# Two softmax attentions with their steps interleaved in another order, three score banks, and all turned blocks copied by ScalarE

## What was changed

Next head's scores are issued in three groups (`scored_at`: blocks 0 to 2, 3 to 5, and the rest) rather than in one run. On TensorE pieces of the gate product, the turns and the weighings stand between the groups; the gate product is cut after three of its eight steps in the differential attention and goes whole in the MLA one. The scores use three banks instead of four and the turns banks 4 and 5 instead of 5 and 0. ScalarE copies all four turned blocks of a head (before: two, and VectorE two). On VectorE a head's filler comes ahead of the next head's maxima, and the low half of an output pair one head later. The number of matmuls, maxima, exponentials and copies is the same. Long runs of removed lines are left out of the diff; they are in the code above.

```diff
--- before.py
+++ after.py
@@ -408,7 +408,13 @@
         w_uq = wk(MLA_UQ, 3)[:, 0:3 * 384].rearrange("p (k c) -> p k c", k=3)
         w_ukv = wk(MLA_UKV)
 
-        SCORES, TURNS = (bank[0], bank[1], bank[2], bank[4]), (bank[5], bank[0])
+        SCORES, TURNS = bank[0:3], (bank[4], bank[5])
+
+        def scored_at(maps):
+
+
+            n_blocks = maps * TB
+            return range(0, 3), range(3, min(6, n_blocks)), range(min(6, n_blocks), n_blocks)
 
         def token_rows(first, t):
 
@@ -897,39 +903,48 @@
                 heads = at_["heads"]
                 mp = len(heads[0]["maps"])
 
-                def exps(h):
...
+                def exps(h, blocks):
+                    for k in blocks:
+                        e = h * mp * TB + k
+                        a, b = k // TB, k % TB
+                        col = (h % 2) * 8 + k
+                        if h >= 2 and k == 0:
+                            act.wait_ge(turned, n.turn + 4 * (h - 1))
+                        act.wait_ge(nmax_ready, n.block + e + 1)
+                        nc.scalar.activation(at_["p"](h, a)[:, b * S:(b + 1) * S], SCORES[(n.block + e) % 3][:], ACT.Exp,
+                                             bias=nmax[:, col:col + 1],
+                                             accum_out=rsum[:, col:col + 1]).then_inc(exp_ready, 1)
+
+                def copies(h, kcs):
+                    for kc in kcs:
                         t = n.turn + 4 * h + kc
                         act.wait_ge(turned, t + 1)
                         if h >= 1:
                             act.wait_ge(head_done, n.head + h)
-                        nc.scalar.activation(at_["pt"](kc)[:], TURNS[t % 2][:], ACT.Copy).then_inc(pt_ready[0], 1)
...
+                        nc.scalar.activation(at_["pt"](kc)[:], TURNS[t % 2][:], ACT.Copy).then_inc(pt_ready[t % 2], 1)
+
+                def output_high(h):
+                    act.wait_ge(head_done, n.head + h + 1)
+                    if at_["split"]:
+                        dst, src = at_["split"](h // 2)[0], bank[3][:]
+                    else:
+                        dst, src = at_["plain"](h // 2)[:, 0:S // 2], bank[3][:, 0:S // 2]
+                    nc.scalar.activation(dst, src, ACT.Copy).then_inc(o_hi_ready, 1)
+                first, middle, rest = scored_at(mp)
+                exps(0, range(mp * TB))
                 fill(fills)
                 for h in range(len(heads)):
-                    if h + 1 < len(heads):
-                        exps(h + 1)
-                    copies(h)
-                    if h + 1 < len(heads):
+                    last = h + 1 == len(heads)
+                    copies(h, (0, 1))
+                    if not last:
+                        exps(h + 1, first)
+                        exps(h + 1, middle)
+                    copies(h, (2, 3))
+                    if not last:
+                        exps(h + 1, rest)
+                    if h % 2:
+                        output_high(h)
+                    if not last:
                         fill(fills + h + 1)
                 n.block += TB * mp * len(heads)
                 n.turn += TB * len(heads)
@@ -1468,13 +1483,12 @@
                 mp = len(heads[0]["maps"])
 
                 def maxima(h):
-                    for a in range(mp):
...
+                    for k in range(mp * TB):
+                        e = h * mp * TB + k
+                        col = (h % 2) * 8 + k
+                        dve.wait_ge(score_ready, n.block + e + 1)
+                        nc.vector.tensor_reduce(nmax[:, col:col + 1], SCORES[(n.block + e) % 3][:], AX.X, ALU.max,
+                                                negate=True).then_inc(nmax_ready, 1)
 
                 def weights(h):
 
@@ -1495,31 +1509,23 @@
                             nc.vector.scalar_tensor_tensor(p, p, rinv[:, col + b:col + b + 1], p2, ALU.mult, ALU.add) \
                                 .then_inc(p_scaled, 1)
 
-                def copies(h):
...
+                def output_low(h):
+                    dve.wait_ge(o_hi_ready, n.opair + h // 2 + 1)
+                    if at_["split"]:
+                        hi, lo_ = at_["split"](h // 2)
+                        ins = nc.vector.tensor_tensor(lo_, bank[3][:], hi.bitcast(F32), ALU.subtract)
+                    else:
+                        ins = nc.vector.tensor_copy(at_["plain"](h // 2)[:, S // 2:S], bank[3][:, S // 2:S])
+                    ins.then_inc(o_ready, 1)
                 maxima(0)
-                weights(0)
-                fill(fills)
                 for h in range(len(heads)):
+                    weights(h)
+                    if h and h % 2 == 0:
+                        output_low(h - 1)
+                    fill(fills + h)
                     if h + 1 < len(heads):
                         maxima(h + 1)
-                    copies(h)
-                    if h + 1 < len(heads):
-                        weights(h + 1)
-                        fill(fills + h + 1)
+                output_low(len(heads) - 1)
                 n.block += TB * mp * len(heads)
                 n.turn += TB * len(heads)
                 n.head += len(heads)
@@ -2107,66 +2113,73 @@
                     n.item += 1
 
             def attention(at_, l, fills):
+
+
                 heads = at_["heads"]
                 mp = len(heads[0]["maps"])
-
...
+                first, middle, rest = scored_at(mp)
+                cut = 3 * (mp - 1)
+
+                def scores(h, blocks):
+                    for k in blocks:
+                        q, keys = heads[h]["maps"][k // TB]
+                        b = k % TB
+                        e = n.block + h * mp * TB + k
+                        if e >= 3:
+                            pe.wait_ge(exp_ready, e - 2)
+                        q_hi, q_lo = (part[:, b * P:(b + 1) * P] for part in q)
+                        k_hi, k_lo = keys
+                        dst = SCORES[e % 3][:]
+                        nc.tensor.matmul(dst, q_hi, k_hi, start=True, stop=False)
+                        nc.tensor.matmul(dst, q_hi, k_lo, start=False, stop=False)
+                        nc.tensor.matmul(dst, q_lo, k_hi, start=False, stop=True).then_inc(score_ready, 1)
+
+                def turn(h, kc):
+                    t = n.turn + 4 * h + kc
+                    if t >= 2:
+                        pe.wait_ge(pt_ready[t % 2], t // 2)
+                    for b in range(TB):
+                        ins = nc.tensor.transpose(TURNS[t % 2][:, b * P:(b + 1) * P],
+                                                  at_["p"](h, 0)[:, b * S + kc * P:b * S + (kc + 1) * P], ident)
+                    ins.then_inc(turned, 1)
+
+                def weigh(h, kc):
+                    t = n.turn + 4 * h + kc
+                    rows = (h % 2) * 64
+                    pe.wait_ge(pt_ready[t % 2], t // 2 + 1)
+                    ins = nc.tensor.matmul(bank[3][rows:rows + 64, :], heads[h]["v"][kc], at_["pt"](kc),
+                                           start=kc == 0, stop=kc == TB - 1)
+                    if kc == TB - 1:
+                        ins.then_inc(head_done, 1)
+                scores(0, first)
+                gate(fills, 0, 4)
+                scores(0, middle)
+                gate(fills, 4, DC)
+                scores(0, rest)
+                branch(l, fills)
+                for h in range(len(heads)):
+                    last = h + 1 == len(heads)
+                    if not last:
+                        scores(h + 1, first)
+                        if cut:
+                            gate(fills + h + 1, 0, cut)
                     pe.wait_ge(p_scaled, (n.head + h + 1) * TB)
-                    rows = (h % 2) * 64
...
+                    turn(h, 0)
+                    turn(h, 1)
+                    if not last:
+                        gate(fills + h + 1, cut, DC)
+                        scores(h + 1, middle)
                     if h == 2:
                         pe.wait_ge(o_ready, n.opair + 1)
                     for kc in range(2, TB):
-                        weigh(kc - 2)
...
+                        weigh(h, kc - 2)
+                        turn(h, kc)
                     if not last:
-                        scores(h + 1)
-                    outputs(h, None if last else fills + h + 1)
+                        scores(h + 1, rest)
+                    weigh(h, TB - 2)
+                    weigh(h, TB - 1)
+                    if not last:
+                        branch(l, fills + h + 1)
                 n.block += TB * mp * len(heads)
                 n.turn += TB * len(heads)
                 n.head += len(heads)
```

More of the change, by code:

```diff
@@ L898, in attention @@
                 mp = len(heads[0]["maps"])
-                def exps(h):
-                    if h >= 2:
-                        act.wait_ge(turned, n.turn + 4 * (h - 1))
-                    for a in range(mp):
[L904 to L910, removed]
-                def copies(h):
```

(15 more changed lines are left out.)

## What the kernel has to compute

```python
def block_softmax_attention(q, k, v, scale):          # MLA: 4 heads, q and k of 96 channels, v of 64
    s = jnp.einsum('bqhd,bkhd->bhqk', qb, k).astype(jnp.float32) * scale
    p = jax.nn.softmax(s, axis=-1)
    return jnp.einsum('bhqk,bkhd->bqhd', p.astype(v.dtype), v)

def block_diff_attention(q1, q2, k1, k2, v, lam, scale):   # 4 heads, two maps each, q and k of 32, v of 64
    s1 = jnp.einsum('bqhd,bkhd->bhqk', qb1, k1).astype(jnp.float32) * scale
    s2 = jnp.einsum('bqhd,bkhd->bhqk', qb2, k2).astype(jnp.float32) * scale
    p = jax.nn.softmax(s1, axis=-1) - lam * jax.nn.softmax(s2, axis=-1)
    return jnp.einsum('bhqk,bkhd->bqhd', p.astype(v.dtype), v)

# second_block, for each layer
for n, o_branch in enumerate((o_mla, o_fnet, o_diff, o_hgrn)):
    gate = jax.nn.sigmoid(gate_logits[..., n * D_MODEL:(n + 1) * D_MODEL])
    merged = merged + gate * (o_branch @ w_branch[l, n])
```

## Baseline

| | |
|---|---|
| Median of three runs | 3931.83 us |
| Profiled execution | 3933.5 us, span 3931.6 us |
| TensorE matmul busy | 3754.0 us (95%), 16592 instructions |
| VectorE busy | 1846.7 us (47%) |
| ScalarE busy | 1344.2 us (34%) |
| GpSimd busy | 255.5 us (6%) |
| Mean granted TensorE clock | 0.972 |
| The four attentions | first matmul of scores at 2040 us (MLA), 2180 us (differential), and again from about 3097 and 3194 us |

### One profiled run, no edit

The page is one execution under the profiler, slowest core; times in us unless marked ns, Lnnn a source line. Parts: engine busy times, 40 slices in busy tenths (PEclk is TensorE's granted clock), DMA queues, the critical chain, the costliest instruction groups (busy, mean ns, idle before and its releaser), DMA issues.

```text
span 3931.6 us, 44945 instructions
## 1 busy us (share of the span) xinstructions
PE 3754.0 (95%) x16592; PEld 2929.9 (75%) x16592; DVE 1846.7 (47%) x2437; ACT 1344.2 (34%) x2070; POOL 255.5 (6%) x154
## 2 busy tenths in 40 slices
PE   6999699999999999999989899999999989999999
PEld 5888478878887777888756577788875666777887
DVE  7743687433334554333363647433335464654333
ACT  3222332223223553232343334332234343433221
POOL 2000200000000000000010102200001010120000
PEclk8999799999999999999999899999999988999999
DMA  7843278433332212333312122333341121233332
GB/s 269 267 128 93 79 240 270 121 96 91 96 95 83 60 54 75 97 95 94 103 43 59 39 67 56 93 91 96 95 118 46 51 53 44 65 89 88 96 97 85
DMA packets 639946, 390.84 MB, mean 99 GB/s; under 512 B 17856, under 2 KB 601408, under 8 KB 638656
## 3 DMA queue, kind: packets, MB, share of 16 engines
q1 hardware_dynamic: 634432, 376.82, 32.5%
q10 hardware_dynamic: 5376, 12.14, 0.9%
HBM read 386.81 MB, written 2.10 MB: 99 GB/s over the span
## 4 chain that ended last, share of the span: by engine, by line
PE 89%; DVE 6%; issue 2%; ACT 2%; POOL 1%; DMA 0%; ACTq 0%; DVEq 0%; POOLq 0%
PE bank L1963 25%; PE bank L1964 24%; PE bank L1965 24%; PE bank L2142 2%; PE bank L2103 1%; PE bank L1978 1%; PE bank L1980 1%; PE bank L1979 1%; PE bank L2135 1%; DVE w_lo L1281 1%; DVE wb_lo L1438 1%; POOL ssum L710 1%; PE bank L2281 1%; PE bank L1989 1%; DVE work L1643 1%
## 5 line engine op out<-in xcount | busy, mean ns | idle before, releaser
L1281 DVE TENSOR_TENSOR w_lo<-stage,w_hi 128x1024 fp32r<-128x1024 f32 x564 | 695.8, 1234 | 1432.1 <-ACT w_hi L773 1431.5
L1963 PE MATMUL bank<-h_hi,w_hi 128*128 128x512 f32 x3008 | 1206.2, 401 | 36.9 <-DVE h_lo L1537 27.1
L1964 PE MATMUL bank<-h_lo,w_hi 128*128 128x512 f32 x3008 | 1181.3, 393 | 0.0
L1965 PE MATMUL bank<-h_hi,w_lo 128*128 128x512 f32 x3008 | 1181.0, 393 | 0.0
L773 ACT ACTIVATE w_hi<-stage 128x1024 fp32r<-128x1024 f32 x564 | 596.6, 1058 | 1226.4 <-PE bank L1965 1218.8
L1963 PEld LDWEIGHTS bank<-h_hi,w_hi 128*128 128x128 f32 x3008 | 572.2, 190 | 175.7 <-DVE h_lo L1537 29.5
L1964 PEld LDWEIGHTS bank<-h_lo,w_hi 128*128 128x128 f32 x3008 | 571.9, 190 | 123.2 <-issue 7.8
L1965 PEld LDWEIGHTS bank<-h_hi,w_lo 128*128 128x128 f32 x3008 | 570.8, 190 | 121.5
L1965 PE MATMUL bank<-a_hi,w_lo 128*128 128x512 f32 x1056 | 410.8, 389 | 0.0
L1963 PE MATMUL bank<-a_hi,w_hi 128*128 128x512 f32 x1056 | 410.8, 389 | 0.0
L1964 PE MATMUL bank<-a_lo,w_hi 128*128 128x512 f32 x1056 | 410.8, 389 | 0.0
(11 more groups left out here) (260 smaller groups left out, 3723.8 us busy)
## 6 DMA issues: line engine op xcount, KB each, us to landing
stage<-in_ffn_w_in SPq DMA_DIRECT2D x176, 512.0 KB, 3.9
stage<-in_w_in SPq DMA_DIRECT2D x108, 512.0 KB, 3.9
stage<-in_w_gate_up SPq DMA_DIRECT2D x88, 512.0 KB, 3.8
ada_stage<-in_ada_w SPq DMA_DIRECT2D x128, 256.0 KB, 4.1
work<-in_ada_w SPq DMA_DIRECT2D x128, 256.0 KB, 5.7
stage<-in_ffn_w_out SPq DMA_DIRECT2D x64, 512.0 KB, 3.6
stage<-in_w_down SPq DMA_DIRECT2D x32, 512.0 KB, 3.7
stage<-in_ffn_w_out SPq DMA_DIRECT2D x32, 384.0 KB, 3.2
```

What stands on the lines that cost most here:

```text
L1281: nc.vector.tensor_tensor(lo, stage[:, slot * WORDS:(slot + 1) * WORDS], hi.bitcast(F32), ALU.subtract).then_inc(w_lo_ready, 1)
L1963: nc.tensor.matmul(dst, wh, chunk(hi, k), start=first and a == 0, stop=False)
L1964: nc.tensor.matmul(dst, wh, chunk(lo, k), start=False, stop=False)
L1965: ins = nc.tensor.matmul(dst, wl, chunk(hi, k), start=False, stop=last and a == len(ks) - 1)
```

## A guess before measuring

TensorE sets the time in both attentions. A differential attention falls from 109 to about 86 us, 23 us less in the first and about as much in the second; with the clock unsure, 3932 - 42 = 3890 us, range 3874 to 3914 us.

## Measured

The kernel now needs 1.4% less time.

| | before | after |
|---|---|---|
| Median | 3931.28 us (3930.14 to 3932.52, 4 runs) | 3876.61 us (3874.91 to 3879.78, 4 runs) |
| Profiled span | 3931.6 us | 3873.0 us |
| TensorE matmul busy | 3754.0 us, 16592 instructions | 3719.0 us, 16592 instructions |
| VectorE, ScalarE busy | 1846.7, 1344.2 us | 1826.0, 1360.0 us |
| Mean granted clock | 0.972 | 0.983 |

The ratio is 0.9861, with a 95% interval of 0.9849 to 0.9872: 54.7 us less. The forecast was 42 us less, 3890 us, in a range of 3874 to 3914 us.

What follows compares the result with a forecast made beforehand.

Steps and rivals of the forecast that it cites:

- four waits for a score bank: First differential attention: TensorE waits four times for a score bank, 11.7 us in all, 6.2 us at the longest.
- much time at half clock: Differential attentions: granted clock 0.78 and 0.79; TensorE busy 95.8 of 109.0 us, much of that at half rate.
- 70 us of matmuls at full clock: Differential attention: score, gate and branch matmuls 50 us, turns and weighings about 20 us by estimate.
- 3 us at the first head: Differential attention: first scores, with nothing scaled to follow them, still cost about 3 us.
- 5 us at the last: Differential attention: the last head's weights, which nothing fills, still cost about 5 us.
- 8 us for short waits at the heads' borders and their clock: Differential attention: short waits at head borders, each with a stretch of lower clock behind it, put at 8 us.
- the discount: Whole kernel: 42 us taken in all, as the clock's part of the gain is less sure.
- 2 us either way: MLA attention: four blocks a head, almost no wait before, so it gains or loses 2 us.
- The way to the other side: Head borders: three banks and queued ScalarE copies give waits over 1 us and halved clock, 3945 us; chance of slower 0.03.

## Looking back

### Why the prediction was right, and where its sizes were off

**The main cause.** The change gains 54.7 us because the next head's scores are cut into groups with gate products, turns and weighings between them. With the scores put back into one run, and all else of the change kept, the kernel took 3934.6 us, as much as before (3931.7 us). Against the best kernel with the scores in one run (four banks, ScalarE's copies and VectorE's scaling ahead of the low half of an output pair: 3915.4 us) the change is 38.8 us faster. With two of the turned blocks' copies put back on VectorE and the groups kept it took 3878.4 us, against 3876.6 us for the whole change.

**Where the time lay.** The prediction put the cost of a differential attention into four waits for a score bank and much time at half clock. Both were there and, but for the last head, both went. Of the 24.6 us that the first one lost (108.2 to 83.7 us, with 314 matmuls in either), 8.8 us were idle time of TensorE (13.2 to 4.4 us); the other 15.8 us were the same matmuls at a granted clock of 0.96 rather than 0.78, where 1.00 is the level of 2.4 GHz and 0.50 that of 1.2 GHz. That the clock is a cost of its own was shown by filling the waits of the kernel before with products that nobody reads: 50 more matmuls in an attention, and it took 94.8 instead of 108.2 us, the whole kernel 3905.9 us. The Trainium skill, in TensorE: Matmul & The Clock Gate, section "A second HAM failure mode: psum-queue depth-cycling", describes a pattern of this kind, short pauses between matmul groups on changing PSUM banks that bring the clock down and up again; this case's trace agrees in part, with a pause of 1.86 us for a bank and a granted clock of 0.50 from 2184.5 to 2194.8 us behind it. Not in all: other falls began ahead of their wait, and a pause of 1.95 us in the MLA attention left the clock at 1.00.

**The sum.** The prediction worked out 86 us for a differential attention: 70 us of matmuls at full clock, 3 us at the first head, 5 us at the last, 8 us for short waits at the heads' borders and their clock. It took off 4 us of the total because the clock was unsure. Measured: 83.7 and 83.1 us. That this is within 3 us of 86 is in part luck, as two errors cancel. The matmuls were put too low: in the first attention they were busy for 79.3 us, about 2.7 us of that owed to the half clock in the last head, so by estimate 76.5 us at full clock. By their starts in the trace the 216 score, gate and branch matmuls take some 53 us rather than 50, and a weighing 0.9 to 1.0 us, where 0.55 us had been assumed; a turn takes 0.4 to 0.6 us rather than 0.7 us. The terms for waits and clock were put too high, 16 us against some 7 us: the first head had no wait at all, since its gate product now stands between its first groups; at the borders one wait of 0.8 us was left, with the clock at 1.00 through it, where 8 us had been set down; and the last head cost about 6 us, a wait of 3.5 us and the half clock of 2246.5 to 2253.3 us. Two times about 25 us make 49.8 us, where the forecast had counted on 46 us less the discount, 42 us.

**The MLA attentions.** The prediction gave them 2 us either way; they gained 3.8 and 4.5 us. The reading that they had almost no wait passed over 3.1 us in each, in which the second turn of a head stood for an exponential (three times, 2.0 us at the longest), because its bank was also a score bank. With turns in banks of their own, that wait is gone from the list of waits. The clock there hardly moved (0.97 and 0.96 before, 0.96 and 0.97 after).

**The way to the other side.** Three banks for four were named as the danger, with 3945 us. The danger is real without the groups: in one run of scores with three banks the MLA attentions took 73.2 and 75.9 us instead of 69.3 and 69.5 us, and the kernel 3934.6 us, while the same run of scores with four banks and the same copies took 3915.4 us. With the groups no block waits for a bank, as other work of 1.6 us or more lies between them, and the third bank costs nothing that the trace shows. Groups with four banks were not run.

**The copies and the low half.** The prediction gave them no term. The copies on ScalarE, together with VectorE's scaling moved ahead of the low half of an output pair, are worth 16 us while the scores stay in one run in four banks (3915.4 us): 5.2 us of scaling no longer stand between that low half and the maxima of the fourth head, and the longest bank wait falls from 6.2 to 1.9 us. On top of the groups the copies are worth 1.8 us, less than the runs of one kernel lie apart. The parts don't add up: they take away the same waits.

**What stays open.** It is not shown whether the pauses or the score matmuls of 32 rows bring the clock down. With the waits filled it still fell three times in an attention, each time with no pause before it, at a cost of about 5 us. In the kernel before, a pause of 1.95 us in the MLA attention, whose score matmuls use 96 rows, did not bring it down. So a pause alone does not explain the eight long stretches of half clock in the two differential attentions. The filling matmuls ended the pauses and also cut the run of 24 score matmuls in two, as the change does into groups of 9, 9 and 6, so neither run tells the two apart; that would take filling with matmuls of 32 rows. Nor was the low half put back in its old place with the groups kept.

### What to carry to other kernels

Where TensorE waits for an in-order neighbour to free a bank, look at the granted clock of the microseconds around the wait before you price it: here a pause of 1.9 us among matmuls of 32 rows went with 10 us at half rate, and the clock was worth more than the pauses (15.8 against 8.8 us in an attention). Put independent products that are in the list anyway between the blocks, in pieces as long as the neighbours need to free a bank; here that left three banks enough and made it irrelevant which engine copies. Put nothing that waits for a late result (here the low half of an output pair, for the last weighing) ahead of work on the same engine that others need next.

### What the runs showed of the hardware that was not expected

- The half clock lasted much longer than the pause: 1.86 us idle, then 0.50 for about 10.3 us with the engine busy throughout, 5 to 6 matmuls in 2 us instead of 11.
- A pause does not bring the clock down by its length alone. Among 32-row score matmuls each of the eight waits of 1.7 to 6.2 us in the kernel before went with 10 us or more at 0.50. In the MLA attentions, with score matmuls of 96 rows, a pause of 1.95 us left the clock at 1.00 in both layers; with three banks and the scores in one run, three of six pauses of 1.7 us there were followed by a stretch at 0.50, a short one. In the kernel after, a pause of 0.8 us at 2191 us left it at 1.00, and one of 3.5 us did not (0.54 from 2246 to 2252 us).
- Matmuls over 32 rows follow each other by the same 0.23 us as those over 128 rows, but with the waits filled, and so with no pause, a run of 12 of them was followed by a stretch of half clock from 2186.8 to 2190.2 us. In groups of nine and six with products of 128 rows between, they had none.
- More matmuls made the kernel faster: 100 products that nobody reads, 22.7 us of work, and it took 25.9 us less.
